# Scores issued between a unit's pieces, loads moved one stage ahead, and hidden values cast before the stage change

### Which function is being tuned?

```python
h = LN0(ALPHA * x + 0.5 * (silu(x @ wg0) * (x @ wu0)) @ wd0)      # gate/up, then down; D_FF = 2816
proj = h @ w_in                                                   # split into all branches
ret_out = (silu(rg) * head_norm(retention(rq, rk, rv))) @ w_ret_o
fo: for each block of 128 queries:                                # forgetting attention, 8 heads of 64
    s = q @ k.T * scale + c_q - c_k                               # c: running sums of log forget gates
    p = softmax(where(kpos <= qpos, s, -inf));  o = p @ v
mo: softmax(mq @ mem_k.T * scale) @ mem_v                         # cross attention, 256 memory tokens, 4 heads
mix = (g0 * ret_out + g1 * (fo @ w_fox_o) + g2 * (mo @ w_mem_o)) @ w_out
h = LN1(ALPHA * h + mix)
y = LN2(ALPHA * h + 0.5 * (silu(h @ wg1) * (h @ wu1)) @ wd1)
```

### What does the change do?

1. In forgetting attention the scores of unit n+2 are issued after the turn of a unit's first piece (and the products of the piece before), no longer after those of its last piece.
2. The keys and values of the first two sample sequences are loaded during the prompt's cross attention, into buffers that forgetting attention uses later for its scores (`p_s`). The causal table and the first two bias tiles of forgetting attention are loaded at the start of the sample's cross attention, ahead of the later sequences' loads.
3. Gate/up's operand parts lie in the memory in which the down stage finds its own (`x_parts`). So the first chunk of hidden values (all but the last tile pair has been stored by then) is cast and its low part taken within the last unit of gate/up. The first two weight tiles of down are split by ScalarE and VectorE in place of GpSimd. SyncE waits for the last stores of the hidden values, and reloads six rows of x, in the down stage in place of gate/up.
4. A tile of ones is set on GpSimd in the retention stage, no longer on VectorE at the start.

```diff
 # phase_fox_prompt, TensorE
                     turn(piece)
                     if piece > 0:
                         products(piece - 1)
-                    if piece + 1 == first[n + 1] and n + 2 < UNITS:
+                    if x == 0 and n + 2 < UNITS:
                         scores(n + 2)
...
 # phase_cross_prompt, SyncE
+                for b in range(2):
+                    load_memory_cache(g, sp, b)
...
+def memory_buffers(g):
+    return [g.p_s[x].rearrange("p s (m c) -> p s m c", m=N_MEM // P) for x in range(2)]
+
+def load_memory_cache(g, sp, b):
+    tiles = memory_buffers(g)
+    for x, name in enumerate(("cache_mem_k", "cache_mem_v")):
+        src = g.io[name][b].rearrange("(m p) h d -> p m (h d)", p=P)
+        sp.dma_start(tiles[x][:, b], src).then_inc(g.e_in_ok[x][b], 16)
...
 # phase_cross_sample, SyncE
-                with sp.Fori(0, NSEQ // 2) as j:
+                sp.dma_start(g.p_causal[:], io["causal"]).then_inc(g.p_causal_ok, 16)
+                for p in range(2):
+                    load_forget_bias(g, sp, neg_d, p)
+                with sp.Fori(1, NSEQ // 2) as j:
...
+def load_forget_bias(g, sp, neg_d, p):
+    src = neg_d[2 * p:2 * p + 2, :].unsqueeze(0).broadcast_to([P, 2, TP])
+    sp.dma_start(g.p_bias[p % 2][:], src).then_inc(g.p_bias_ok[p % 2], 16)
...
 # phase_fox_prompt, SyncE
-                sp.dma_start(causal[:], g.io["causal"]).then_inc(causal_ok, 16)
-                for p in range(PAIRS):
-                    if p >= 2:
-                        sp.wait_ge(taken, 2 * NCH * (p - 1))
+                for p in range(2, PAIRS):
+                    sp.wait_ge(taken, 2 * NCH * (p - 1))
+                    load_forget_bias(g, sp, neg_d, p)
...
+def first_hidden(g):
+    return g.xh[:, 0:FC, :], g.xl[:, 0:FC, :]
+
+def hidden_high(g, act, layer, f, hi):
+    act.wait_ge(g.hid_ok[f], 16 * (layer + 1))
+    g.nc.scalar.copy(hi[:, f, 0:T], g.br[:, f, 0:T]).then_inc(g.hh_ok[layer], 1)
+
+def hidden_low(g, dve, layer, f, hi, lo):
+    dve.wait_ge(g.hh_ok[layer], f + 1)
+    g.nc.vector.tensor_tensor(lo[:, f, 0:T], g.br[:, f, 0:T], hi[:, f, 0:T].bitcast(F32), ALU.subtract)\
+        .then_inc(g.hl_ok[layer], 1)
...
 # phase_up, SyncE
                 reload_x(g, sp, slice(4, 6), 0)
-                for s in range(2):
-                    sp.wait_ge(stored[s], 16 * pairs)
-                reload_x(g, sp, slice(0, 6), 1)
...
 # phase_up, ScalarE
+                            if u == 3 and not more and q in (0, 2):
+                                for f in range(q, q + 2):
+                                    hidden_high(g, act, layer, f, hid_hi)
...
 # phase_up, VectorE
                             result(n, u, i, dst)
+                            if u == 3 and not more and i in (0, 2):
+                                for f in range(i, i + 2):
+                                    hidden_low(g, dve, layer, f, hid_hi, hid_lo)
...
 # phase_down, SyncE
+                for s in range(2):
+                    sp.wait_ge(g.hid_stored[layer][s], 16 * (FT // 2))
+                reload_x(g, sp, slice(0, 6), 1)
...
 # phase_down, GpSimd
-                        with pool.Fori(0, HALF) as j:
+                        with pool.Fori(1 if c == 0 else 0, HALF) as j:
...
 # phase_down, ScalarE
+                w.first_high(act, FC)
                 for c in range(chunks):
-                    for f in range(tiles_of(c)):
-                        came(act, c, f)
+                    for f in range(tiles_of(c) if c > 0 else 0):
+                        act.wait_ge(loaded[c % 2], 16 * ((c + 1) // 2))
...
 # phase_down, VectorE
-                lows(0)
+                w.first_low(dve, FC)
...
 # build_step
+        x_parts = g.sb(ctx, "x_parts", [P, 2 * KD * TW], F32R)
+        g.xh, g.xl = (x_parts[:, i * KD * TW:(i + 1) * KD * TW].rearrange("p (k t) -> p k t", t=TW) for i in range(2))
+        half = SEVEN * (KD // 2) * HB
+        combos = [x_parts[:, i * half:(i + 1) * half].rearrange("p (q k t) -> p q k t", q=SEVEN, t=HB) for i in range(2)]
+        room = x_parts[:, 2 * half:2 * half + 4 * (KD // 2) * P].rearrange("p (q k c) -> p q k c", q=4, c=P)
```

More of the change, by code:

```diff
@@ L269, with __init__ @@
     SUMS = (2, 3, 5, 6)
-    def __init__(self, g, ctx, s, tag):
+    def __init__(self, g, s, tiles):
         self.g, self.s = g, s
-        self.hi, self.lo = (g.sb(ctx, f"xc_{n}{s}_{tag}", [P, SEVEN, KD // 2, HB], F32R) for n in ("hi", "lo"))
+        self.hi, self.lo = tiles
     def open(self, x, sums):
@@ L564, in _ @@
                 nc.vector.memset(g.res[:, :, T:TW], 0.0)
-                nc.vector.memset(g.ones[:], 1.0)
                 def low_part(i, dst, src):
@@ L671, in cast @@
             act.wait_ge(self.summed, {2: 1, 3: 2, 4: 3, 6: 4}[q])
-        self.g.nc.scalar.copy(self.g.w_hi[:, q], left_factor(self.g, self.fs, 0, q)).then_inc(self.high, 1)
+        self.g.nc.scalar.copy(self.g.w_hi[q], left_factor(self.g, self.fs, 0, q)).then_inc(self.high, 1)
     def remainder(self, engine, ops, q):
         engine.wait_ge(self.high, q + 1)
-        ops.tensor_tensor(self.g.w_lo[:, q], left_factor(self.g, self.fs, 0, q), self.g.w_hi[:, q].bitcast(F32),
+        ops.tensor_tensor(self.g.w_lo[q], left_factor(self.g, self.fs, 0, q), self.g.w_hi[q].bitcast(F32),
                           ALU.subtract).then_inc(self.low, 1)
@@ L710, in phase_up @@
     with ExitStack() as ctx:
-        other = Combos(g, ctx, 1, f"f{layer}")
+        other = Combos(g, 1, [g.sb(ctx, f"xc_{n}1_f{layer}", [P, SEVEN, KD // 2, HB], F32R) for n in ("hi", "lo")])
         other.open(g.res, [two_blocks(g.res[:, r:r + 2, set_cols(0)]) for r in (0, 2)])
@@ L721, in phase_up @@
         made, copied = g.sem(f"u_made{layer}"), g.sem(f"u_copied{layer}")
-        stored = [g.sem(f"u_stored{s}_{layer}") for s in range(2)]
+        stored = g.hid_stored[layer]
+        hid_hi, hid_lo = first_hidden(g)
         def quarters(tile):
@@ L769, in fill @@
                         pool.wait_ge(high, n * 7 + (q + 1))
-                        nc.gpsimd.tensor_tensor(w_lo[:, q], left_factor(g, g.fs, m, q), w_hi[:, q].bitcast(F32), ALU.subtract)\
+                        nc.gpsimd.tensor_tensor(w_lo[q], left_factor(g, g.fs, m, q), w_hi[q].bitcast(F32), ALU.subtract)\
                             .then_inc(low, 1)
@@ L800, in unit @@
                             for x, (wt, src) in enumerate(((w_hi, xc[s].hi), (w_hi, xc[s].lo), (w_lo, xc[s].hi))):
-                                mm = nc.tensor.matmul(dst, wt[:, q, k, :], src[:, q, k, :],
+                                mm = nc.tensor.matmul(dst, wt[q][:, k, :], src[:, q, k, :],
                                                       start=(k == 0 and x == 0 and q not in (3, 6)),
@@ L821, in high_part @@
                         act.wait_ge(prod, free)
-                    nc.scalar.copy(w_hi[:, q], left_factor(g, g.fs, m, q)).then_inc(high, 1)
+                    nc.scalar.copy(w_hi[q], left_factor(g, g.fs, m, q)).then_inc(high, 1)
                 def gate(n, s):
@@ L941, in first_parts @@
                             dve.wait_ge(high, x + 1)
-                            nc.vector.tensor_tensor(w_lo[:, x], left_factor(g, g.fs, 0, x), w_hi[:, x].bitcast(F32),
+                            nc.vector.tensor_tensor(w_lo[x], left_factor(g, g.fs, 0, x), w_hi[x].bitcast(F32),
                                                     ALU.subtract).then_inc(low, 1)
@@ L978, in phase_down @@
         loaded = [g.sem(f"f_loaded{s}_{layer}") for s in range(2)]
-        hh_ok, hl_ok = g.sem(f"f_hh{layer}"), g.sem(f"f_hl{layer}")
+        hh_ok, hl_ok = g.hh_ok[layer], g.hl_ok[layer]
         scaled, padded = g.sem(f"f_scaled{layer}"), g.sem(f"f_padded{layer}")
@@ L1637, in _ @@
             def _(pool):
+                nc.gpsimd.memset(g.ones[:], 1.0)
                 nc.gpsimd.memset(qz[:], 0.0).then_inc(zeroed, 1)
@@ L2187, in _, with phase_cross_sample @@
                 place(NCH - 1, 1)
-def phase_cross_sample(g):
+def memory_buffers(g):
[5 more added lines that the diff above has]
+        sp.dma_start(tiles[x][:, b], src).then_inc(g.e_in_ok[x][b], 16)
+def phase_cross_sample(g, neg_d):
     nc, io = g.nc, g.io
@@ L2198, in phase_cross_sample @@
         q = [g.sb(ctx, f"e_q{s}", [P, H_M, ROW]) for s in range(2)]
-        kin = [g.sb(ctx, f"e_kin{s}", [P, MT, H_M * DM]) for s in range(2)]
-        vin = [g.sb(ctx, f"e_vin{s}", [P, MT, H_M * DM]) for s in range(2)]
+        (kin, vin), (k_in_ok, v_in_ok) = memory_buffers(g), g.e_in_ok
         kts = g.sb(ctx, "e_kts", [P, MT, H_M, P])
@@ L2208, in phase_cross_sample @@
         ov, ot = g.ps(ctx, "e_ov", [P, DM]), g.ps(ctx, "e_ot", [P, P])
-        k_in_ok = [g.sem(f"e_k_in_ok{s}") for s in range(2)]
-        v_in_ok = [g.sem(f"e_v_in_ok{s}") for s in range(2)]
         zeroed, q_ok = g.sem("e_zeroed"), g.sem("e_q_ok")
@@ L2233, in _ @@
                         sp.wait_ge(k_turned, j * 2 + (e + 1))
-                        sp.dma_start(kin[e][:], ks).then_inc(k_in_ok[e], 16)
```

(48 more changed lines are left out.)

### What did one profiled run look like?

One profiled execution on the slowest core, in us unless ns is written; L12 is line 12 of the kernel. 1 busy time (PEld: TensorE's weight loads), 2 busy tenths in 40 slices (PEclk: granted clock), 3 DMA queues, 4 the chain that ended last, 5 costly groups with the idle time before them and its releaser, 6 DMA issues. The chain is left out here.

```text
span 3320.6 us, 60339 instructions
## 1 busy us (share of the span) xinstructions
PE 3082.7 (93%) x22136; PEld 2829.7 (85%) x22136; DVE 1255.3 (38%) x2353; ACT 976.7 (29%) x1953; POOL 1059.0 (32%) x1080
## 2 busy tenths in 40 slices
PE   7999998999998998788999999999895999998997
PEld 6999998998897898555888777777695999998997
DVE  6433333234407332555121033333536333333335
ACT  5333333001201111345100044444245333332002
POOL 0444442333220221022211155555271444442331
PEclk9999999999998999899999999999897999999998
DMA  7222214221102212210211199999442222214212
GB/s 229 79 77 77 77 65 162 71 82 41 42 26 59 58 39 68 95 46 23 62 51 41 46 320 336 326 335 333 129 128 65 78 77 77 77 59 172 98 58 79
DMA packets 289046, 362.68 MB, mean 109 GB/s; under 512 B 19232, under 2 KB 204012, under 8 KB 287604
## 3 DMA queue, kind: packets, MB, share of 16 engines
q1 hardware_dynamic: 264148, 284.99, 26.6%
q0 software_dynamic: 24736, 75.52, 6.6%
HBM read 314.24 MB, written 46.20 MB: 109 GB/s over the span
## 5 line engine op out<-in xcount | busy, mean ns | idle before, releaser
L801 PE MATMUL u_b<-xc_hi_f,u_w_hi 128*128 128x272 f32 x2464 | 717.7, 291 | 35.3 <-DVE br L900 15.0
L801 PE MATMUL u_b<-xc_hi_f,u_w_lo 128*128 128x272 f32 x2464 | 715.7, 290 | 0.0
L801 PE MATMUL u_b<-xc_lo_f,u_w_hi 128*128 128x272 f32 x2464 | 712.2, 289 | 0.0
L801 PEld LDWEIGHTS u_b<-xc_hi_f,u_w_hi 128*128 128x128 f32 x2464 | 466.5, 189 | 36.8 <-issue 36.8
L801 PEld LDWEIGHTS u_b<-xc_lo_f,u_w_hi 128*128 128x128 f32 x2464 | 467.5, 190 | 0.0
L801 PEld LDWEIGHTS u_b<-xc_hi_f,u_w_lo 128*128 128x128 f32 x2464 | 466.4, 189 | 0.0
L770 POOL TENSOR_TENSOR u_w_lo<-br,u_w_hi 128x512 fp32r<-128x512 f32 x231 | 298.5, 1316 | 335.8 <-ACT u_w_hi L822 335.8
L900 DVE TENSOR_TENSOR br<-br,u_b 128x272 f32<-128x272 f32 x440 | 184.2, 435 | 552.4 <-PE u_b L801 545.5
L834 ACT COPY br<-u_b 128x272 f32<-128x272 f32 x352 | 126.5, 386 | 424.5 <-PE u_b L801 423.3
L1082 DVE SCALAR_TENSOR_TENSOR br<-f_acc,br 128x1092 f32 x80 | 103.5, 1294 | 323.6 <-PE f_acc L214 323.6
L2968 POOL DMA_DIRECT2D br<-cache_fox_v x256 | 138.4, 541 | 176.7 <-PE d_ov L3050 141.9
(11 more groups left out here) (450 smaller groups left out, 6347.9 us busy)
## 6 DMA issues: line engine op xcount, KB each, us to landing
br<-cache_fox_k SPq DMA_DIRECT2D x256, 256.0 KB, 5.6
br<-cache_fox_v POOLq DMA_DIRECT2D x256, 256.0 KB, 5.5
hid_d<-br SPq DMA_DIRECT2D x44, 544.0 KB, 3.1
mem<-w_ffn_down SPq DMA_DIRECT2D x80, 256.0 KB, 2.9
mem<-w_out SPq DMA_DIRECT2D x24, 512.0 KB, 4.1
mem<-w_ffn_gate SPq DMA_DIRECT2D x11, 1024.0 KB, 5.6
br<-w_ffn_up SPq DMA_DIRECT2D x11, 1024.0 KB, 5.5
br<-w_ffn_gate SPq DMA_DIRECT2D x11, 1024.0 KB, 5.6
```

The lines of the kernel that those rows point to most:

```text
L801: mm = nc.tensor.matmul(dst, wt[:, q, k, :], src[:, q, k, :], start=(k == 0 and x == 0 and q not in (3, 6)), stop=(k == H - 1 and x == 2), ...
```

### How long did it take before?

| | us |
|---|---|
| median of 3 runs | 3319.87 (3319.83 to 3326.34) |
| profiled execution, its own time | 3322.62 |
| its span in the profile | 3320.6 |
| TensorE busy (PE) | 3082.7, 93% |
| VectorE, GpSimd, ScalarE busy | 1255.3, 1059.0, 976.7 |
| mean granted TensorE clock | 0.965 of full speed |

### What happened to the run time?

The edit saved 0.59% of the run time.

The changed kernel takes 3303.31 us (median of 5 runs, 3299.95 to 3308.61) against 3321.8 us before (median of 5, 3319.83 to 3326.34). The ratio is 0.9941 with a 95% interval of 0.9925 to 0.9956: faster by 0.6%, or 19.6 us (15 to 25) by the ratio; the two medians lie 18.5 us apart. The profiled execution took 3301.44 us.

What follows compares the result with a forecast made beforehand. The kernel was taken as bound by TensorE almost everywhere, so only gaps where it stands still can be won. Terms of 11.4, 4.6, 2.4 and 4 us sum to 22.4, giving 3297.5 us; predicted 3298, range 3289 to 3308.

Steps and rivals of the forecast that it cites:

- The keys of the cross attention: Cross attention: with the keys already there, the longest wait of 6.8 us leaves only a 2.2 us restart; 4.6 us gained.
- The bias loads ahead of later keys: Cross attention: the two bias loads, now standing ahead of later keys, were expected to cost nothing.
- The start of forgetting attention: VectorE, waiting for the bias until 1426.30, could begin when the first half of scores is ready, about 1423.9; 2.4 us.
- Inside forgetting attention: Scores between a unit's pieces cover 16 waits for VectorE's copy, 6.8 us; scores may wait a little for banks; 4 us.
- The passages: Up to down, twice: earlier end of SyncE's list, earlier casts, fewer waits in the first tile; 5.7 us a layer, 11.4 in all.
- The first part: Up to down: SyncE ends some 2.9 us sooner, and earlier casts and weight splits take off another 2 us.
- the further gain of 0.8 us a layer inside the first tile: Down's first tile: waits on the later low parts go away, about 0.8 us.

### Why the total came out and the terms did not

The prediction gave 3298 us (3289 to 3308) by four terms that sum to 22.4 us; 3303.3 us were measured, 19.6 us less than before by the ratio. The main cause of the gain is forgetting attention, 9.5 us of the 20.9 by which the span shrank, and inside it the place of the scores: with that one line put back alone the stage took 8.8 us more from its first transposes on (139.6 us in place of 130.8), and the kernel took 3313.0 us in place of 3303.3 (medians). Next come the two passages from gate/up to down (5.5 us) and the keys loaded early (4.8 us). Two terms came out near and two missed in opposite directions (+3.4 and -5.9 us), so that the total came out close is in part luck.

**The keys of the cross attention: forecast 4.6 us, measured 4.8.** A wait of 6.8 us for the first keys shrank to a restart of 2.0 us. With the loads put back alone it was 6.4 us again. The bias loads ahead of later keys were forecast to cost nothing, and no cost showed: the stretch behind them took 40.8 us in the traces of before and after.

**The start of forgetting attention: forecast 2.4 us, measured 2.1** up to the first transposes, of which the change gave 1.6. The forecast let VectorE begin when the first half of the scores is ready, some 3.1 us after TensorE began them. But the matmuls of the two halves alternate and end together, and VectorE began at 3.92 us (5.48 before). The other 0.5 us was the granted clock: with the loads as changed and only the scores put back, the first transposes came 9.9 us after the first scores, against 11.5 before and 9.4 in the changed kernel.

**Inside forgetting attention: forecast 4 us, measured 7.4**, and by estimate 8.9 at equal clock: the changed kernel's trace has one pair of heads at a clock of 0.95, which took 35.0 us in place of 33.6, and the trace of before has none. The mechanism was right, the size of one term was not. The forecast took the 16 waits of the second transposes for VectorE's copy at the 6.8 us that the waits view lists, and 2.8 off for scores that wait for their banks. The second figure held: leaving out each run's first and longest wait, the listed waits of the scores were 5.1 us before (9.5 - 4.4) and 8.0 after (10.8 - 2.8). The first was too small. In one pair of heads the four second transposes took, from start to the start of what follows, 2.03, 1.29, 1.13 and 0.97 us before, and 1.02, 0.80, 0.58 and 0.37 us after: 2.65 us gained, where the listed waits are 0.78 + 0.27 + 0.33 + 0.39 = 1.77. An idle time in the list begins at the end of the last matmul's record, but in these traces matmuls that follow each other without a wait start before the record ahead has ended (eight such transposes in a row take 1.02 us up to the start of what follows, so four take half of that, 0.51 us, while four records last 0.66); so each of these four waits cost some 0.2 us more than it shows. As an estimate, four such pairs give 10.6 us; the waits of the transposes for ScalarE, which the forecast left out, shrank by 1.3 (3.0 to 1.7); less 2.9 for the scores that is 9.0, near the 8.9 at equal clock.

**The passages: forecast 11.4 us, measured 5.5** between the traces of before and after, and 7.4 against the changed kernel with the old passage put back alone, whose ratio to the kernel before was 0.9960. The first part held: TensorE's wait shrank by 4.7 and 4.2 us (from 11.2 and 11.3 to 6.5 and 7.1), where 4.9 was forecast from an earlier end of SyncE's list and earlier casts; how much each of these two gave was not separated. And the casts in the last unit of gate/up cost nothing there: layer 1's gate/up took 487.7 us in both traces. The step that failed is the further gain of 0.8 us a layer inside the first tile, which was put down to waits for the later low parts. The trace of before lists no such wait. From its first product to that of the next tile the first tile took 7.6 us in layer 0, where the next took 6.0, and it ran at half the clock for its first 3.4 us, half of which is about the difference. After the change it ran at half clock for 5.7 us in layer 0 and 4.9 in layer 1 and took 8.7 and 8.3 us (7.6 and 7.5 before), so about 1 us of each shorter wait did not reach the total. That the shorter wait caused this is not shown: with the old passage put back, after pauses of 11.1 and 11.5 us, the first tile also ran at half clock for 4.9 and 5.4 us and took 8.3 and 8.5 us. The length of the slow stretch differs between executions, and of the 1.9 us between 5.5 and 7.4 that difference makes 1.8 (0.7 in layer 0 and 1.1 in layer 1).

In layer 1 the third tile then waited 1.2 us for its weights, whose loads now queue behind the hidden chunk that had moved up with the stage. With those loads issued ahead of the chunk that wait was gone. The Trainium skill says ("DMA: Bandwidth & Descriptors", section "Two DMAs through the same engine are not ordered") that descriptors in one queue of one DMA engine start in order. That run agrees, the weights being ready for a split 8.3 us after their issue at the latest, in place of 13.3.

**What stays open.** The ratios alone separate none of these sizes: their intervals are 8 to 11 us wide, and that of the changed kernel (0.9925 to 0.9956, to 3321.8 us) overlaps each of those of the kernels with one part put back (to 3326.4 us, in another batch of runs). The sizes rest on single traces, in which stretches at a lower clock move a stage by 1 to 3 us. The trace of before has no such stretch among its later pairs of heads, while that of the changed kernel and those of its four variants have one each; whether the change brings it is open. The time of the kernel with the weights' loads ahead of the chunk is known from one run only. The tile of ones set on GpSimd had no term in the forecast and was not put back alone.

### What carries over to other kernels?

Price a short wait between pipelined matmuls by the distance of starts, with and without it, and not by the listed idle time; sixteen waits of 0.3 to 0.8 us here were worth half as much again. Before a stage's first tile is priced, see what it really loses: here it lost no time to waits but ran at half the clock, for 3 to 6 us in different executions, which moved the gain by about 1 us a passage. Compare traces at equal clock, stretch by stretch, on both sides of a difference. When a stage starts sooner its transfers are issued sooner too, in the order of one list: put first what is needed first.

### What did the runs show of the hardware?

- At the passage from gate/up to down TensorE stood still and then ran at half clock. After pauses of 11.2 and 11.3 us (before) it did so for 3.4 and 3.1 us; after pauses of 11.1 and 11.5 us (old passage put back) for 4.9 and 5.4 us; after pauses of 6.5 and 7.1 us (changed) for 5.7 and 4.9 us. The pause alone does not tell how long the slow stretch lasts.
- The granted clock fell to 0.65 in a 10 us stretch of the sample's last products in one trace and stayed at 1.00 in the other, with the same instructions; a pair of heads at 0.95 took 1.1 to 1.5 us longer than one at 1.00.
